# Last projection step by output tile, and the final norm weight on ScalarE

## The diff under test

The last `out` step is done tile by tile: all eight K tiles for the first 128 outputs, then all eight for the second, and each half signals by itself. Its eviction and its squares follow in halves, and the sum over features waits for the second half of the squares only ahead of the last of its three parts. After the last square ScalarE multiplies the eight tiles of `yT` by the norm weight; VectorE's last loop multiplies by the roots alone, two tiles in one instruction, and signals once for two. A semaphore that nothing waited for (`c_split`) is gone.

```diff
+                def last_products(s):
+                    for f in range(2):
+                        for uu, n in enumerate(s.units):
+                            pe.wait_ge(w_split, n + 1)
+                            for k in range(4):
+                                K = 4 * uu + k
+                                for q, (l, r) in enumerate(PASSES):
+                                    last = nc.tensor.matmul(blk[s.p][:, f, 0:TOK], w_part(l, n)[:, k * DH + f * P:k * DH + (f + 1) * P],
+                                                            (mghi, mglo)[r][:, K, :], start=(K == 0 and q == 0), stop=(K == KT - 1 and q == 2))
+                        last.then_inc(y_half, 1)
...
+                        if s is STEPS[-1]:
+                            last_products(s)
+                            return
...
@@ ScalarE: squares of the last step, and the multiplication behind them @@
+                            for f in range(2):
+                                act.wait_ge(y_made, s.j + f + 1)
+                                nc.scalar.activation(zs[1][:, f, :], yT[:, 2 * s.j + f, :], ACT.Square).then_inc(ysq_made, 1)
...
+                act.wait_ge(ysq_made, 5)
+                for ft in range(KT):
+                    last = nc.scalar.activation(yT[:, ft, :], yT[:, ft, :], ACT.Copy, scale=norm_f[:, ft:ft + 1])
+                    if ft % 2:
+                        last.then_inc(y_weighted, 1)
...
@@ TensorE: sums over the features @@
-                    if n == 1:
-                        pe.wait_ge(ysq_made, 4)
+                    if n:
+                        pe.wait_ge(ysq_made, 3 + n)
...
@@ VectorE: eviction of the last step @@
+                            if s.j == 3:
+                                dve.wait_ge(y_half, f + 1)
...
+                            if s.j == 3:
+                                last.then_inc(y_made, 1)
...
@@ VectorE: last loop @@
-                for ft in range(KT):
-                    nc.vector.scalar_tensor_tensor(out=yT[:, ft, :], in0=yT[:, ft, :], scalar=norm_f[:, ft:ft + 1], in1=side[Y_BANKS[0]][:, P:P + TOK],
-                                                   op0=ALU.mult, op1=ALU.mult).then_inc(y_scaled, 1)
+                for n in range(KT // 2):
+                    two = yT[:, 2 * n:2 * n + 2, :]
+                    dve.wait_ge(y_weighted, n + 1)
+                    nc.vector.tensor_tensor(two, two, side[Y_BANKS[0]][:, P:P + TOK].unsqueeze(1).broadcast_to([P, 2, TOK]), ALU.mult).then_inc(y_scaled, 1)
...
@@ SyncE @@
-                    sp.wait_ge(y_scaled, f + 2)
+                    sp.wait_ge(y_scaled, f // 2 + 1)
```

More of the change, by code:

```diff
@@ L318, in build @@
         const_loaded, more_const_loaded, c_loaded, wif_loaded = sem("const_loaded"), sem("more_const_loaded"), sem("c_loaded"), sem("wif_loaded")
-        c_sig, c_zero, c_silu, c_hi, c_split, wif_hi, wif_split = (
-            sem(n) for n in ("c_sig", "c_zero", "c_silu", "c_hi", "c_split", "wif_hi", "wif_split"))
+        c_sig, c_zero, c_silu, c_hi, wif_hi, wif_split = (
+            sem(n) for n in ("c_sig", "c_zero", "c_silu", "c_hi", "wif_hi", "wif_split"))
         rows_taken, mod_turned, mod_made = sem("rows_taken"), sem("mod_turned"), sem("mod_made")
@@ L349, in build @@
             sem(n) for n in ("y_made", "ysq_made", "y_step", "ysum", "ycol", "yms", "ypow", "ydiag", "ybcast", "y_scaled", "y_stored"))
+        y_half, y_weighted = sem("y_half"), sem("y_weighted")
         def w_raw(n):
@@ L725, in evacuate @@
                     elif s.kind == "out":
-                        act.wait_ge(y_made, s.j + 1)
                         if s.j >= 2:
                             act.wait_ge(ysum, s.j - 1)
-                        nc.scalar.activation(zs[s.j % 2][:, :, :], yT[:, 2 * s.j:2 * s.j + 2, :], ACT.Square).then_inc(ysq_made, 1)
+                        if s.j < 3:
+                            act.wait_ge(y_made, s.j + 1)
+                            nc.scalar.activation(zs[s.j % 2][:, :, :], yT[:, 2 * s.j:2 * s.j + 2, :], ACT.Square).then_inc(ysq_made, 1)
+                        else:
+                            for f in range(2):
+                                act.wait_ge(y_made, s.j + f + 1)
+                                nc.scalar.activation(zs[1][:, f, :], yT[:, 2 * s.j + f, :], ACT.Square).then_inc(ysq_made, 1)
                 def hook(name, arg):
@@ L1337, in evacuate @@
                     elif s.kind == "out":
-                        block_done(dve, s)
+                        if s.j < 3:
+                            block_done(dve, s)
                         if s.j == 0:
@@ L1347, in evacuate @@
                                                                       op0=ALU.mult, op1=ALU.add)
-                        last.then_inc(y_made, 1)
+                            if s.j == 3:
+                                last.then_inc(y_made, 1)
+                        if s.j < 3:
+                            last.then_inc(y_made, 1)
                 def merged_low(s):
@@ L1633, in _ @@
                 dve.wait_ge(c_hi, 1)
-                nc.vector.tensor_tensor(few_c[1], csil[:, :, 0:2], few_c[0].bitcast(F32), ALU.subtract).then_inc(c_split, 1)
+                nc.vector.tensor_tensor(few_c[1], csil[:, :, 0:2], few_c[0].bitcast(F32), ALU.subtract)
                 first_squares()
```

## What the kernel has to compute

```python
def rmsnorm(x, g):
    xf = x.astype(jnp.float32)
    y = xf * lax.rsqrt(jnp.mean(xf * xf, axis=-1, keepdims=True) + EPS)
    return (y * g.astype(jnp.float32)).astype(x.dtype)
...
    return x + gate[:, None] * (merged @ w_out), Cn, nn_, mn     # mixer_layer
...
    y_prompt = rmsnorm(xp, norm_f)
    y_sample = rmsnorm(xs, norm_f)
```

## Baseline

| | before |
|---|---|
| time, median of 3 runs | 849.42 us (848.95 to 852.77) |
| time of the profiled execution | 849.35 us |
| its span on the slowest core | 847.7 us |
| spans of the eight cores | 843.7 to 847.7 us |
| TensorE busy | 816.6 us (96%) |
| VectorE, ScalarE, GpSimd busy | 415.2, 277.5, 77.2 us |
| chain that ended last, by engine | TensorE 90%, DMA 4%, VectorE 2% |
| granted TensorE clock, 832 to 835, 835 to 838, 838 to 848 us | 1.00, 0.94, 0.50 |

### Its profile

One profiled execution on the slowest core, in us unless ns is written; L12 is line 12 of the kernel. 1 busy time (PEld: TensorE's weight loads), 2 busy tenths in 40 slices (PEclk: granted clock), 3 DMA queues, 4 the chain that ended last, 5 costly groups with the idle time before them and its releaser, 6 DMA issues.

```text
span 847.7 us, 13321 instructions; the slowest of 8 cores (843.7 to 847.7 us)
## 1 busy us (share of the span) xinstructions
PE 816.6 (96%) x5084; PEld 736.2 (87%) x5084; DVE 415.2 (49%) x704; ACT 277.5 (33%) x403; POOL 77.2 (9%) x80
## 2 busy tenths in 40 slices
PE   3899999999999999999999999999999999999995
PEld 1599999999988888888888888888999999988994
DVE  2566979867432223321432242124434655777773
ACT  1266767674530112111211031013253322333330
POOL 1033533300000000000000000000100000000121
PEclk9699999999999999999999999999999999999997
DMA  8999888656760004100310030003586623476942
GB/s 259 334 255 294 242 220 234 165 139 187 179 173 1 1 1 99 50 1 1 101 50 0 1 100 26 1 1 100 163 276 179 183 78 117 125 190 186 201 150 77
DMA packets 30877, 108.90 MB, mean 128 GB/s; under 512 B 3660, under 2 KB 3916, under 8 KB 30048
## 3 DMA queue, kind: packets, MB, share of 16 engines
q1 hardware_dynamic: 27072, 91.70, 38.5%
q0 software_dynamic: 3744, 16.36, 6.6%
HBM read 97.15 MB, written 10.90 MB: 127 GB/s over the span
## 4 chain that ended last, share of the span: by engine, by line
PE 90%; DMA 4%; DVE 2%; SPq 1%; issue 1%; ACT 1%; POOLq 0%; DVEq 0%; ACTq 0%; POOL 0%
PE blk L883 36%; PE blk L922 28%; PE blk L899 8%; PE side L998 5%; DMA mod_b<-w_mod 2%; PE side L971 2%; DMA wlo_raw<-w_units 2%; PE side L1038 2%; PE side L1036 1%; SPq L480 1%; PE blk L855 1%; PE side L1017 1%; PE side L1096 1%; PE blk L870 1%; PE side L1058 1%
## 5 line engine op out<-in xcount | busy, mean ns | idle before, releaser
L883 PE MATMUL blk<-whi,hrem 128*128 128x512 f32 x896 | 283.1, 392 | 0.0
L883 PEld LDWEIGHTS blk<-whi,hrem 128*128 128x128 f32 x896 | 168.3, 188 | 36.2
L1220 DVE TENSOR_TENSOR wlo<-wlo_raw,whi 128x1024 fp32r<-128x1024 f32 x119 | 152.8, 1304 | 85.9 <-ACT whi L662 83.3
L883 PE MATMUL blk<-wlo,hrem 128*128 128x512 f32 x448 | 174.9, 390 | 0.0
L922 PE MATMUL blk<-hown,whi 128*128 128x272 f32 (+1 forms) x848 | 170.0, 296 | 0.0
L662 ACT ACTIVATE whi<-wlo_raw 128x1024 fp32r<-128x1024 f32 x119 | 123.1, 1052 | 93.6 <-DMA wlo_raw<-w_units 93.5
L922 PEld LDWEIGHTS blk<-hown,whi 128*128 128x128 f32 x848 | 136.5, 188 | 0.2
L1316 DVE SCALAR_TENSOR_TENSOR kslot<-blk,ew,kslot 128x256 fp32r<-128x256 f32 x56 | 27.0, 483 | 213.0 <-ACT vslot L713 213.0
L922 PE MATMUL blk<-hown,wlo 128*128 128x272 f32 (+1 forms) x424 | 127.6, 301 | 0.6 <-DVE stage L1311 0.6
L711 ACT ACTIVATE kslot<-blk,ew 128x256 fp32r<-128x256 f32 x56 | 26.6, 474 | 256.5 <-PE blk L883 241.2
L883 PEld LDWEIGHTS blk<-wlo,hrem 128*128 128x128 f32 x448 | 84.2, 188 | 17.1
(11 more groups left out here) (267 smaller groups left out, 1025.2 us busy)
## 6 DMA issues: line engine op xcount, KB each, us to landing
wlo_raw<-w_units SPq DMA_DIRECT2D x119, 512.0 KB, 5.1
hrem_raw<-x_rem SPq DMA_DIRECT2D x14, 512.0 KB, 8.7
mod_a<-w_mod SPq DMA_DIRECT2D x12, 512.0 KB, 14.6
own_d<-stage SPq DMA_DIRECT2D x20, 272.0 KB, 6.1
wlo_end_raw<-w_units SPq DMA_DIRECT2D x9, 512.0 KB, 6.1
run_state<-state POOLq DMA_DIRECT2D x4, 514.0 KB, 6.6
state_d<-run_state POOLq DMA_DIRECT2D x4, 514.0 KB, 6.1
Sh<-state_d POOLq DMA_DIRECT2D x4, 514.0 KB, 5.4
```

Source lines behind the costliest of these rows:

```text
L883: last = nc.tensor.matmul(b[:, c, :], hrem[l][:, 2 * s.g + c, K, :], w_part(r, n)[:, k * 512:(k + 1) * 512], start=(K == 0 and q == 0), st ...
L1220: nc.vector.tensor_tensor(w_part(1, n), w_raw(n), w_part(0, n).bitcast(F32), ALU.subtract).then_inc(w_split, 1)
```

## Expected

TensorE was taken to bound nearly the whole kernel, leaving only the tail at stake: about 1.5 us off the path plus 0.25 to 0.5 us at the end, about 1.9 us, 849.4 to 847.5 us, range 846.0 to 848.9.

## On the chip

About level: a run takes 0.23% less time than it did.

| | before | changed |
|---|---|---|
| median, 22 runs each | 850.60 us | 848.77 us |
| span of the profiled execution, slowest core | 847.7 us | 845.2 us |
| spans of the eight cores | 843.7 to 847.7 us | 841.1 to 845.2 us |

The ratio is 0.9977 (95% interval 0.9968 to 0.9985), which is 850.6 x 0.0023 = 1.96 us, with the interval 1.3 to 2.7 us. The kernel became faster by less than half a per cent.

What follows compares the result with a forecast made beforehand.

Steps and rivals of the forecast that it cites:

- VectorE's last loop: After the broadcast: four operations of 544 columns take 2.9 us instead of eight in 3.4; the end gains 0.25 to 0.5 us.
- the last projection step done tile by tile: Behind the last product: two evictions, a 272-column square and six sums remain, taking about 1.5 us off the path.
- 0.59 + 0.23 + 0.70: Tail behind the last product: microseconds saved on evictions, square and sums, in that order, about 1.5 us together.
- ScalarE's multiplications: Before the broadcast: eight new ones, about 0.44 us each, 3.5 us in all, end near 838.5 us and cost nothing.
- The feared slowing of the second tile's products: Last step: first tile's eviction and square stretch that half step from 3 to 6 us, kernel about 850.5 us; given little chance.
- the gain came from ahead of the last product: Experiments' rival: removing the signal ends the last product about 1.6 us earlier, kernel 1.5 to 2 us faster; no chance stated.

## Afterwards

### Why the prediction was right

- The main cause of the gain is the last projection step done tile by tile. Its first tile is evicted and squared while TensorE still makes the second, and behind the last product stay two evictions instead of four (1.17 to 0.64 us), a square of half the width (0.67 to 0.44 us) and six sums instead of twelve (1.39 to 0.72 us). That is 1.43 us, where the prediction had 0.59 + 0.23 + 0.70, about 1.5. With this part alone the time from the last product to the last loop fell from 8.19 to 6.58 us in the mean over the cores, the same mean as with the whole change, and that kernel took 0.9 to 4.9 us less than the one before.
- The mean gain of 1.61 us there is larger than 1.43, because the twelve sums ran at a lower clock on two of the eight cores before (a granted clock of 0.63 and 0.58, and 1.82 and 2.00 us instead of 1.39); with the change the six sums left took 0.72 us on every core, and the broadcast behind them 1.55 and 1.41 us on two cores instead of 1.74. The prediction had no term for this.
- That ScalarE's multiplications cost nothing was right. They took 3.41 us (estimate 3.5) and ended 1.9 us before the last loop started. A 272-column square took 0.43 us in the timeline (estimate 0.44), although a 544-column one took 0.66: half the width is not half the time, so a split pays only where the first half is hidden. The Trainium skill, "VectorE: DVE Perf Modes", section on the TRN2 errata, says the same: a fixed extra per instruction, for ScalarE 224 cycles beside one per column. By its figures 272 columns are an estimated 0.41 us and 544 are 0.64; the trace agrees.
- VectorE's last loop was forecast at 2.9 us instead of 3.4, with 0.25 to 0.5 us of that reaching the end, since the stores follow each other closely. The loop became shorter than forecast (3.35 to 2.62 us in the mean), but only 0.22 us reached the end in the mean over all cores (5.97 to 5.75): the last store's issue ended 3.12 us after the loop's start instead of 3.77, and the end of the span came 2.63 us behind that issue instead of 2.20. With the norm weight moved alone the gain there was 0.21 us (5.97 to 5.76), and no change showed in the times (ratio 0.9994, 0.9970 to 1.0019). The bytes hold back the rest, at least in part: with half of them stored, loop to end took 4.74 us instead of 5.75. The lower bound of the term, 0.25 us, was missed by little: on two cores a store's issue took 743 and 1289 ns instead of about 338, and loop to end 6.10 and 6.42 us; without these two cores the gain is 5.97 - 5.58 = 0.39 us.
- The feared slowing of the second tile's products did not come: the last step's 48 products took 6.07 us on every core before and after, with an eviction and a square running beside them.
- Sum: 1.9 us forecast, 1.96 us measured (1.3 to 2.7), and 1.83 us found in the trace behind the last product. That it came out so near is in part luck: the gain from the clock, about 0.2 us (1.61 - 1.43), made up for most of what the other terms fell short (1.43 for 1.5 us, 0.22 for 0.25 to 0.5). The forecast of 847.5 us was 1.3 us low because it started from 849.42 us, and the kernel before had a median of 850.60 us in the later runs.

That the gain came from ahead of the last product, by the semaphore signal that the change also removes, was tested: with that signal alone taken out the kernel took 1.0020 times the time of before (0.9999 to 1.0041), so at most 0.1 us less.

### What to carry to other kernels

At the end of a kernel, where engines work one after another, split the last producer's step so that each output finishes early, and not its inputs: what the consumers do for the first part is then hidden, and only the second part's share stays. Size such a change by the rows behind the last product alone, and look for it there over all cores, since what lies ahead scatters by more than it is worth. When the last loop is shortened, ask whether the stores behind it have gaps; once they run back to back, further microseconds go to the DMA.

### What the runs showed of the hardware

The granted clock of TensorE fell in the tail, and where depended on the core. On core 6 of the kernel before it was 1.00 during the twelve sums, on core 1 of the same execution 0.58, that is mostly the lower of the two levels (1.2 of 2.4 GHz). The windows (core; stretch, its length, busy time and count by engine, clock, DMA share, GB/s), first core 6, then core 1:

```profile
836.00:837.60 1.60, 1.38 (x12) 1.26 (x12) 0.03 (x1) 0.00 (x0) 0.00 (x0) 1.00 0.00 0
...
831.20:833.30 2.10, 1.99 (x12) 1.88 (x12) 0.00 (x0) 0.00 (x0) 0.00 (x0) 0.58 0.00 0
```

On core 6 TensorE had waited 1.74 us for evictions and square ahead of these sums; in the changed kernel, where six of them fill that wait, it was 0.26 us ahead of the last six (core 4), and the clock there was 1.00. In the kernel with only the signal removed, the stretch to the last loop took 8.06 to 8.89 us by core, which is how an unchanged tail came out at 14.38 us in the mean; with the twelve sums at 0.50 (core 4) they took 2.22 us. Over all profiled executions, leaving out the cores at 0.81 told of below, the twelve sums took longer than 1.39 us on 10 of 20 cores with the old last step, and the last six took 0.72 us on all 18 cores with the step by tiles. So the change saved more than the shortened terms on some cores. That the shorter wait kept the clock up fits these rows but was not tested by itself.

In the profiled execution of the step by tiles alone cores 6 and 7 had mean clocks of 0.970 and 0.972 and spans of 850.0 and 850.1 us, the other six 0.982 to 0.989 and 841.0 to 846.5 us. The mean hides where it happened: the clock of core 6 was 1.00 from 100 to 770 us and 0.81 from 780 to 835 us, and that of core 4 of the same execution stayed at 1.00 from 760 to 835 us. The kernels with the norm weight moved alone, with the signal taken out alone and with half the bytes stored show the same fall to 0.81 at about 775 us, on two, two and four cores. What sets it off is open. It costs more than the change is worth.

The long issues of a store, 743 ns on core 0 and 1289 ns on core 4 of the changed kernel, have no cause that was shown; the other six cores had at most 344 ns. One of 1277 ns stands on core 0 of the kernel with the norm weight moved alone, which has the shorter loop too. On the 32 cores of the kernels with the old loop or with half the bytes none took over 403 ns.
